# Moving sums of a pooling mixer computed only over the columns that are read, and a share of the last tile's sums formed by VectorE

## The chip, the cores and the metric

The kernel runs as one program on the eight cores of one Trainium2 chip. Each core computes one prompt sequence and sixteen sample sequences; the cores exchange nothing. The metric is the device time of the slowest core in microseconds (us); lower is better.

## What is computed

A two-layer decoder step. Layer 0 mixes tokens with a gated DeltaNet, layer 1 with a causal pooling mixer, and each is followed by a feed-forward block with a short convolution. The change touches the pooling mixer alone:

```python
POOL_WINDOWS = (2, 4, 8, 16)          # one window for each group of 256 channels
def pool_mixer(h, prev, start_pos, w_grp, scale):
    hcat = jnp.concatenate([prev.astype(h.dtype), h], axis=1)      # 15 earlier rows in front
    csum = jnp.cumsum(hcat.astype(jnp.float32), axis=1)
    ...
    for gi, win in enumerate(POOL_WINDOWS):
        wsum = csum[:, off:off + L, lo:hi] - csum[:, off - win:off - win + L, lo:hi]
        cnt = jnp.minimum(win, pos + 1).astype(jnp.float32)[None, :, None]
        pooled = wsum / cnt - hf[..., lo:hi]
        outs.append(jnp.einsum('blc,ce->ble', pooled, w_grp[gi].astype(jnp.float32)))
    out = jnp.concatenate(outs, axis=-1) * scale.astype(jnp.float32)
```

A sample sequence has 8 new tokens and 15 kept ones, a core's prompt 16 + 2048 tokens.

## The kernel before

Channels lie on the 128 partitions in eight blocks (dc 0 to 7), tokens in the columns. The prompt is cut into six tiles of 272, 384, 384, 384, 384 and 256 columns; the last tile also carries the core's samples, 16 x 8 = 128 columns. A tile k passes three stages: A (output projection of layer 0, first feed-forward block), B (the pooling mixer, with the input projection of tile k+2 between its steps) and C (second feed-forward block). The chunk steps of the DeltaNet of a later tile are woven between the steps of A, B and C. Tiles 4 and 5 have no tile k+2, so their stage B holds the mixer alone; tile 4's still has DeltaNet steps of tile 5 woven in, tile 5's has nothing else at all.

Every engine works through its own instructions in program order and waits on semaphores. In the code each engine has a generator for the stage, and slot numbers (m) fix the order within one engine:

- `dve_mix`, slots 0 to 3: VectorE writes the normed input of blocks 6, 7, then 4, 5, then 2, 3, then 0, 1 into `hn` (line 1456), whose first 15 columns hold the tail of the tile before. The samples have their own `hn`, sixteen rows of 15 + 8 = 23 columns.
- `pool_window` (line 1431): GpSimd forms the moving sums by doubling. Level 0 adds a column and its neighbour, level 1 sums two columns apart, level 2 four, level 3 eight. Group gi covers blocks 2gi and 2gi+1 and needs gi+1 levels: window 16 (gi 3) four levels, window 8 three, window 4 two, window 2 one. `WIN_OPS` gives the order: gi 3 first, and within a level both blocks. In the last tile each step is two instructions, prompt (P) then samples (S): 20 + 20 sums. They alternate between two buffers, `s1` and `s2`.
- `dve_means` (line 1482), slots 5, 9, 12 and 14 for gi 3, 2, 1, 0: VectorE divides the sum and subtracts the token, in the last tile four instructions (P, P, S, S) for each group.
- `pe_mix` (line 1506): TensorE maps the pooled blocks, two matmuls per block. `dve_mix` adds the result to the residual (line 1465, "maps" below), at slots 9, 10, 13, 14, 16, 17, 18 and 19 for blocks 6, 7, 4, 5, 2, 3, 0, 1. GpSimd squares the even blocks (line 804) and ScalarE the odd ones; TensorE sums the squares (line 823), ScalarE makes the row factor (lines 833 and 835), VectorE the normed input of the second feed-forward block (line 841), whose matmuls are at line 930 (932 for the samples). The squares of block 6 come right behind gi 1's sums on GpSimd, those of block 4 behind gi 0's.

Two waits of a sum matter below: level 0 of a group overwrites a buffer and so waits for the last level of the group before it (`S["win"], k, g, dc + 2, gi + 1`), and level 1 waits until that group's mean has been read (`S["pl"], k, g, dc + 2`).

Of the kernel before, what the change touches and what calls it, by code (L numbers as in the profile page):

```python
# [9 lines left out]
ALU = mybir.AluOpType  # L10
# [10 lines left out]
WINS = (2, 4, 8, 16)  # L21
# [32 lines left out]
class Banks:  # L54
# [36 lines left out]
    "xh": "the right edge of a normed tile is kept",  # L91

    "sqP": "GpSimd's squares of a block", "sqh": "the squares of head blocks", "hal": "the left edge of a normed tile", "inj": "a sample's state stands before its tokens in PSUM",
    "spl": "a step of the decay factors' split", "h": "a gated tile", "ad": "tap 2 is added to a projection tile", "tl": "a tail is kept", "win": "a step of the window sums", "cpool": "a GpSimd step of a chunk", "iniP": "constants",
}
NW = 7
NSS = 6
# [86 lines left out]
WIN_OPS = [(gi, dc, lev) for gi in (3, 2, 1, 0) for lev in range(gi + 1) for dc in (2 * gi, 2 * gi + 1)]  # L184
# [115 lines left out]
def S8(ap):  # L300
    return ap.rearrange("p (s t) -> p s t", t=8)
# [24 lines left out]
class Program:  # L326
# [1062 lines left out]
    def pool_mix(self, pool, k, m):  # L1389
        S, b, st = self.S, self.b, TILES[k]  # L1390
        if m == 0:
            pool.wait_ge(S["x"], k, "F0", 7)
            pool.e.tensor_copy(out=b["hn"][:, :, 0:15], in_=self.HP[:]).then_inc(*S["win"].mark(k, "halo"))
            pool.wait_ge(S["win"], k, "halo")
        for op, at in zip(WIN_OPS, WIN_AT):
            if at == m:
                self.pool_window(pool, k, *op)
        if m == 17:
            n = st.nP
            pool.e.tensor_copy(out=self.HP[:], in_=b["hn"][:, :, n:n + 15]).then_inc(*S["tl"].mark(k, "M", "P"))  # L1400
        for dc in range(0, 8, 2):
            if MAP_SLOT[dc] + 1 == m:
                self.pool_sq(pool, k, "F1", dc)
        if m == 21:
            self.pool_halo(pool, k, "F1")
# [4 lines left out]
            i = pool.e.tensor_copy(out=mb["new"][:, dc], in_=mb["hn"][:, dc, :].rearrange("p (s w) -> p s w", w=23)[:, :, 8:23])  # L1410
        i.then_inc(*self.S["tl"].mark(k, "M", "S"))

    def pool_window(self, pool, k, gi, dc, lev):
        S = self.S
        for g, kind, off, n, hn, s1, s2, WW in self.mix_segs(k):
            smp = kind == "S"
            sl = (lambda ap, a, z: ap.rearrange("p (s w) -> p s w", w=23)[:, :, a:z]) if smp else (lambda ap, a, z: ap[:, a:z])
            sh, lo = 1 << lev, (1 << (lev + 1)) - 1
            buf = WIN_BUF[gi]
            dst = (s1, s2)[buf[lev]][:, dc % 2, :]  # L1420
            if lev:
                src = (s1, s2)[buf[lev - 1]][:, dc % 2, :]
                pool.wait_ge(S["win"], k, g, dc, lev - 1)
                if lev == 1 and gi < 3:
                    pool.wait_ge(S["pl"], k, g, dc + 2)
            else:
                src = hn[:, dc, :]
                pool.wait_ge(S["xn"], k, "M", dc)
                if gi < 3:
                    pool.wait_ge(S["win"], k, g, dc + 2, gi + 1)  # L1430
            pool.e.tensor_tensor(out=sl(dst, lo, WW), in0=sl(src, lo, WW), in1=sl(src, lo - sh, WW - sh), op=ALU.add).then_inc(*S["win"].mark(k, g, dc, lev))  # L1431

    def act_mix(self, act, k, m):
        S, st, R = self.S, TILES[k], self.ring
# [6 lines left out]
    def dve_mix(self, dve, k, m):  # L1441
        S, b, st, R = self.S, self.b, TILES[k], self.ring
        rs, xT = self.row_factor(k, "M"), self.xT[k % 3]
        if m < 4:
            if st.last:
                dve.wait_ge(S["ldst"], k, "M")
            dve.wait_ge(S["rs"], k, "M")
            for dc in (6 - 2 * m, 7 - 2 * m):
                for g, kind, off, n, hn, s1, s2, WW in self.mix_segs(k):
                    xin, r = xT[:, dc, off:off + n], rs[:, off:off + n]  # L1450
                    if kind == "S":
                        dst = hn[:, dc, :].rearrange("p (s w) -> p s w", w=23)[:, :, 15:23]
                        xin, r = S8(xin), S8(r)
                    else:
                        dst = hn[:, dc, 15:15 + n]
                    i = dve.e.scalar_tensor_tensor(out=dst, in0=xin, scalar=self.vcol("nm1", dc), in1=r, op0=ALU.mult, op1=ALU.mult)  # L1456
                i.then_inc(*S["xn"].mark(k, "M", dc))
        for gi in range(4):
            if MEAN_SLOT[gi] == m:
                self.dve_means(dve, k, gi)  # L1460
        for dc in range(8):
            if MAP_SLOT[dc] == m:
                xv = xT[:, dc, 0:st.NT]
                dve.wait_ge(S["dn"], k, "M", dc)
                dve.e.scalar_tensor_tensor(out=xv, in0=R.of(k, "M", dc)[:, 0:st.NT], scalar=self.vcol("psc", dc), in1=xv, op0=ALU.mult, op1=ALU.add).then_inc(*S["x"].mark(k, "M", dc))
        if F1_NORM <= m < F1_NORM + 4:
            self.dve_norm(dve, k, "F1", "nf1", 2 * (m - F1_NORM))
            self.dve_norm(dve, k, "F1", "nf1", 2 * (m - F1_NORM) + 1)
        if m == F1_NORM + 4:
            self.dve_halo(dve, k, "F1")  # L1470

    def dve_means(self, dve, k, gi):
        S, st = self.S, TILES[k]
        for g, kind, off, n, hn, s1, s2, WW in self.mix_segs(k):
            smp = kind == "S"
            sl = (lambda ap, a, z: ap.rearrange("p (s w) -> p s w", w=23)[:, :, a:z]) if smp else (lambda ap, a, z: ap[:, a:z])
            for dc in (2 * gi, 2 * gi + 1):
                src = (s1, s2)[WIN_BUF[gi][gi]][:, dc % 2, :]
                PL = self.U[k % 3][:, dc, off:off + n]
                first = not smp and st.first  # L1480
                dve.wait_ge(S["win"], k, g, dc, gi)
                dve.e.scalar_tensor_tensor(out=S8(PL) if smp else PL, in0=sl(src, 15, WW), scalar=1.0 / WINS[gi], in1=sl(hn[:, dc, :], 15, WW),
                                           op0=ALU.mult, op1=ALU.subtract).then_inc(*S["pl"].mark(*((k, g, dc, "all") if first else (k, g, dc))))
                if first:
                    t15 = self.b["tmp15"]
                    ic = self.cst[:, C_INVC + gi * 15:C_INVC + gi * 15 + 15]
                    if dc != 6:
                        dve.wait_ge(S["pl"], k, g, dc - 1 if dc % 2 else dc + 3)
                    dve.wait_ge(S["pl"], k, g, dc, "all")
                    dve.e.tensor_tensor(out=t15, in0=src[:, 15:30], in1=ic, op=ALU.mult).then_inc(*S["pl"].mark(k, g, dc, "cnt"))  # L1490
                    dve.wait_ge(S["pl"], k, g, dc, "cnt")
                    dve.e.tensor_tensor(out=PL[:, 0:15], in0=t15, in1=hn[:, dc, 15:30], op=ALU.subtract).then_inc(*S["pl"].mark(k, g, dc))
# [663 lines left out]
```

## Time and profile before

| | us |
|---|---|
| median of 3 runs | 2214.42 (2210.67 to 2217.96) |
| the profiled execution | 2220.36 |
| its span on the slowest core (core 5) | 2218.8 |
| spans of the eight cores | 2201.0 to 2218.8 |

| engine | busy us | share of the span |
|---|---|---|
| TensorE (PE) | 1855.6 | 84% |
| VectorE (DVE) | 1479.3 | 67% |
| ScalarE (ACT) | 1206.5 | 54% |
| GpSimd (POOL) | 922.1 | 42% |

The sums of line 1431 are 140 instructions of GpSimd, 109.0 us of its busy time. A share of the span is an average over stages with different limits; what bounds a stage has to be read in that stage.

### The profile page before, as it was taken

What the parts mean: (1) busy time and instruction counts of PE and PEld (TensorE: products, weight loads), DVE (VectorE), ACT (ScalarE), POOL (GpSimd) and SP (SyncE); (2) the same over time, 40 slices, a digit from 0 to 9 for tenths busy, and PEclk for the clock granted to TensorE, in tenths of its full rate; (3) what the DMA queues carried; (4) which work ended last, traced back from release to release, by engine and by line L of the source; (5) the groups of instructions that cost most, each with busy time, mean ns of one, the idle gap of its engine ahead of it and who ended that gap; (6) DMA issues with size and microseconds to landing.
All of it is one profiled execution on the core that took longest, in us unless ns stands there. A gap on an engine that the chain in (4) does not pass through costs nothing.

```text
span 2218.8 us, 46662 instructions; the slowest of 8 cores (2201.0 to 2218.8 us)
## 1 busy us (share of the span) xinstructions
PE 1855.6 (84%) x14974; PEld 1231.7 (56%) x14974; DVE 1479.3 (67%) x2559; ACT 1206.5 (54%) x2397; POOL 922.1 (42%) x1135
## 2 busy tenths in 40 slices
PE   4667877777888998999898999896998969989497
PEld 2444565645655554665554565564565635468285
DVE  2454667577656777856778856759758667667484
ACT  3434657548537647746647746645754625346173
POOL 3520634345433555432455433442423354523632
PEclk9765899989998999999999999998999979989689
DMA  9991787648998766887565667753444446985254
GB/s 172 152 106 38 157 160 136 137 136 153 188 197 207 148 201 149 179 183 236 145 211 153 176 174 178 192 190 107 148 156 163 151 143 235 304 289 183 95 169 141
DMA packets 112394, 373.77 MB, mean 168 GB/s; under 512 B 12816, under 2 KB 14864, under 8 KB 111376
## 3 DMA queue, kind: packets, MB, share of 16 engines
q1 hardware_dynamic: 83968, 272.12, 37.4%
q0 software_dynamic: 28192, 98.68, 30.0%
q8 instruction: 129, 2.11, 0.4%
q14 instruction: 105, 0.86, 0.1%
HBM read 411.62 MB, written 70.90 MB: 217 GB/s over the span
## 4 chain that ended last, share of the span: by engine, by line
PE 53%; DVE 15%; issue 12%; ACT 9%; DMA 6%; POOL 4%; DVEq 0%; ACTq 0%; SPq 0%; POOLq 0%
PE pb L930 23%; PE pb L1325 12%; DVE arena L1028 6%; PE pb L1735 4%; PE pb L1567 2%; PE pb L932 2%; PE pb L921 2%; PE pb L1722 2%; DMA WS<-wts 2%; DVE U L841 2%; PE pb L823 1%; ACT arena L1824 1%; ACT arena L1238 1%; DVE arena L1902 1%; DMA w<-WS 1%
## 5 line engine op out<-in xcount | busy, mean ns | idle before, releaser
L930 PE MATMUL pb<-U,WS 128*128 128x386 bf16 (+5 forms) x5376 | 984.7, 322 | 56.7 <-DVE arena L1028 37.9
L1028 DVE SCALAR_TENSOR_TENSOR arena<-pb,vecs_sb,arena 128x384 f32<-128x384 f32 (+3 forms) x1428 | 822.0, 601 | 201.1 <-ACT arena L1238 101.8
L930 PEld LDWEIGHTS pb<-U,WS 128*128 128x128 bf16 x5376 | 521.9, 101 | 343.4 <-issue 107.2
L1238 ACT ACTIVATE arena<-pb,vecs_sb 128x384 f32<-128x384 f32 (+2 forms) x528 | 345.2, 659 | 240.8 <-PE pb L930 213.2
L1302 POOL TENSOR_TENSOR arena<-arena 128x384 bf16<-128x384 f32 (+2 forms) x264 | 241.4, 915 | 463.2 <-ACT arena L1252 403.7
L1824 ACT ACTIVATE arena<-pb 128x512 bf16<-128x512 f32 (+1 forms) x461 | 259.9, 581 | 264.7 <-PE pb L1735 175.8
L1325 PE MATMUL pb<-arena,WS 128*128 128x384 bf16 (+1 forms) x2112 | 378.6, 320 | 9.1 <-DMA WS<-w 5.2
L1325 PEld LDWEIGHTS pb<-arena,WS 128*128 128x128 bf16 x2112 | 197.2, 98 | 108.9 <-issue 12.9
L1917 DVE TENSOR_TENSOR arena<-pb,msk 128x512 bf16<-128x512 f32 (+1 forms) x238 | 156.8, 671 | 122.7 <-PE pb L1722 120.5
L717 POOL DMA_DIRECT2D WS<-wts x182 | 105.3, 580 | 269.1 <-PE pb L1325 70.9
L804 POOL TENSOR_TENSOR sqF<-xT 128x384 bf16<-128x384 f32 (+1 forms) x120 | 100.6, 840 | 260.7 <-DVE xT L1361 178.9
L812 ACT ACTIVATE sqF<-xT 128x384 bf16<-128x384 f32 (+1 forms) x120 | 60.0, 502 | 224.8 <-DVE xT L1361 113.6
L1735 PE MATMUL pb<-arena 128*128 128x128 bf16 (+1 forms) x1472 | 148.1, 230 | 37.5 <-DVE arena L1917 17.9
L932 PE MATMUL pb<-U,WS 128*128 128x128 bf16 x896 | 169.5, 235 | 0.0
L1735 PEld LDWEIGHTS pb<-arena 128*128 128x128 bf16 (+1 forms) x1472 | 107.7, 102 | 87.1 <-issue 62.1
L1361 DVE TENSOR_TENSOR xT<-pb,xT 128x384 f32<-128x384 f32 (+1 forms) x96 | 51.6, 538 | 128.6 <-PE pb L1325 127.7
L1252 ACT ACTIVATE arena<-arena 128x384 f32<-128x384 f32 (+2 forms) x264 | 132.8, 503 | 2.3 <-DVE arena L1028 1.7
L1431 POOL TENSOR_TENSOR arena<-arena 128x398 f32<-128x398 f32 (+13 forms) x140 | 109.0, 811 | 30.8 <-DVE arena L1456 19.8
L823 PE MATMUL pb<-sqF,ones_m 128*128 128x384 bf16 (+1 forms) x240 | 67.8, 345 | 47.3 <-POOL sqF L804 39.5
L1722 PE MATMUL pb<-arena 128*128 128x128 bf16 (+1 forms) x808 | 80.5, 228 | 22.4 <-ACT arena L1824 14.3
L891 POOL TENSOR_TENSOR arena<-arena 128x384 f32<-128x384 f32 (+1 forms) x60 | 57.5, 959 | 98.6 <-DVE arena L1028 96.5
L954 ACT ACTIVATE arena<-arena 128x384 bf16<-128x384 f32 (+2 forms) x144 | 69.8, 486 | 52.6 <-POOL arena L891 34.2
(178 smaller groups left out, 2253.7 us busy)
## 6 DMA issues: line engine op xcount, KB each, us to landing
WS<-w SPq DMA_DIRECT2D x264, 512.0 KB, 4.5
WS<-wts POOLq DMA_DIRECT2D x120, 512.0 KB, 8.5
WS<-w SPq DMA_DIRECT2D x130, 352.0 KB, 3.7
w<-WS SPq DMA_DIRECT2D x48, 512.0 KB, 7.1
WS<-wts POOLq DMA_DIRECT2D x62, 352.0 KB, 6.8
w<-WS SPq DMA_DIRECT2D x32, 352.0 KB, 6.0
w<-wts POOLq DMA_DIRECT2D x17, 512.0 KB, 18.8
xT<-xin SPq DMA_DIRECT2D x20, 384.0 KB, 12.3
```

The source lines that it names most:

```text
L930: i = pe.e.matmul(pb[:, 0:nP + H], lhsT=w, rhs=xn[:, 0:nP + H], start=(kc == 0), stop=(kc == 7), skip_group_check=st.last)
L932: i = pe.e.matmul(groups(pb, nP + H, 16, H)[:, :, H:], lhsT=w, rhs=S8(xn[:, nP + H:nP + H + 128]), start=False, stop=(kc == 7), skip_group ...
L1028: return dve.e.scalar_tensor_tensor(out=acc, in0=pb[:, tap:tap + n], scalar=w, in1=acc, op0=ALU.mult, op1=ALU.add)
L1238: act.e.activation(out=self.acc(k, sg, s), in_=pb[:, 2:2 + st.wide(2)], func=AF.Identity, bias=self.vcol(fcb, fc), scale=self.vcol(fcw, 2 ...
L1252: act.e.activation(out=self.gate(k, sg, i), in_=self.acc(k, sg, 2 * i), func=AF.Silu).then_inc(*S["silu"].mark(k, sg, i))
L1302: ins = pool.e.tensor_tensor(out=h[:, 0:st.nP], in0=sa[:, 0:st.nP], in1=acc[:, 0:st.nP], op=ALU.mult)
L1325: ins = pe.e.matmul(pb[:, 0:n], lhsT=w[:, j, :], rhs=b["hT"][:, i, 0:n], start=(i == 0), stop=(i == 21))
L1431: pool.e.tensor_tensor(out=sl(dst, lo, WW), in0=sl(src, lo, WW), in1=sl(src, lo - sh, WW - sh), op=ALU.add).then_inc(*S["win"].mark(k, g, ...
L1722: i = mm(p[0:L, sl(hh)], lhsT=v["LI"][0:L, sl(h)], rhs=idb if lev == 1 else B[0:L, sl(h)], start=True, stop=True)
L1735: i = mm(p[0:L, sl(hh)], lhsT=a[0:L, sl(h)], rhs=c[0:L, sl(h)], start=True, stop=True)
L1824: cp = lambda out, in_, sc=1.0: act.e.activation(out=out, in_=in_, func=AF.Copy, scale=sc)
L1917: tt(out=h3(out[0:L, cs], L), in0=h3(P()[0:L, 0:4 * L], L), in1=m, op=ALU.mult).then_inc(*mark(k, "A", j, "-" + name))
```

## The change

The range over which a level is computed now begins at `lo = 15 + 2*sh - WINS[gi]` instead of `2*sh - 1`, where `sh` is the level's shift. For gi 3 this is the same. For the prompt columns gi 2 begins 8 columns later in each of its levels, gi 1 12 and gi 0 14: 2 x (3 x 8 + 2 x 12 + 14) = 124 columns less in each tile, in 12 instructions. In the sample rows the 22, 20 and 16 columns of gi 2's levels become 14, 12 and 8, the 22 and 20 of gi 1's become 10 and 8, the 22 of gi 0's become 8, each times 16 rows.

In the last tile the samples' sums of gi 3 (8 instructions) and gi 1 (4 instructions) are issued by VectorE: gi 3's in slot 3, behind the last normed block and ahead of gi 3's means in slot 5; gi 1's in slot 10, behind the map of block 6 and ahead of that of block 7. They mark a semaphore of their own, "wid". GpSimd keeps all prompt sums and the samples' sums of gi 2 and gi 0; the first of each of these waits for VectorE's last sum of the group ahead.

```diff
             if at == m:
-                self.pool_window(pool, k, *op)
+                self.window(pool, k, *op, "win")
...
-    def pool_window(self, pool, k, gi, dc, lev):
+    def window(self, e, k, gi, dc, lev, mine):
         S = self.S
         for g, kind, off, n, hn, s1, s2, WW in self.mix_segs(k):
+            if self.sums(g, gi) != mine:
+                continue
             smp = kind == "S"
             sl = (lambda ap, a, z: ap.rearrange("p (s w) -> p s w", w=23)[:, :, a:z]) if smp else (lambda ap, a, z: ap[:, a:z])
-            sh, lo = 1 << lev, (1 << (lev + 1)) - 1
+            sh = 1 << lev
+            lo = 15 + 2 * sh - WINS[gi]
             buf = WIN_BUF[gi]
             dst = (s1, s2)[buf[lev]][:, dc % 2, :]
             if lev:
                 src = (s1, s2)[buf[lev - 1]][:, dc % 2, :]
-                pool.wait_ge(S["win"], k, g, dc, lev - 1)
+                e.wait_ge(S[mine], k, g, dc, lev - 1)
                 if lev == 1 and gi < 3:
-                    pool.wait_ge(S["pl"], k, g, dc + 2)
+                    e.wait_ge(S["pl"], k, g, dc + 2)
             else:
                 src = hn[:, dc, :]
-                pool.wait_ge(S["xn"], k, "M", dc)
+                e.wait_ge(S["xn"], k, "M", dc)
                 if gi < 3:
-                    pool.wait_ge(S["win"], k, g, dc + 2, gi + 1)
-            pool.e.tensor_tensor(out=sl(dst, lo, WW), in0=sl(src, lo, WW), in1=sl(src, lo - sh, WW - sh), op=ALU.add).then_inc(*S["win"].mark(k, g, dc, lev))
+                    e.wait_ge(S[self.sums(g, gi + 1)], k, g, dc + 2, gi + 1)
+            e.e.tensor_tensor(out=sl(dst, lo, WW), in0=sl(src, lo, WW), in1=sl(src, lo - sh, WW - sh), op=ALU.add).then_inc(*S[mine].mark(k, g, dc, lev))
+
+    def sums(self, g, gi):
+
+        return "wid" if g and gi % 2 else "win"
...
                 i.then_inc(*S["xn"].mark(k, "M", dc))
+        if st.last:
+            for op in WIN_OPS:
+                if op[0] == {3: 3, 10: 1}.get(m):
+                    self.window(dve, k, *op, "wid")
...
-                dve.wait_ge(S["win"], k, g, dc, gi)
+                dve.wait_ge(S[self.sums(g, gi)], k, g, dc, gi)
```

## Rows read from the trace of the kernel before

**Rows 1.** Busy times, mixers of tiles 2, 4, 5: length, PE, PEld, DVE, ACT, POOL, clock, DMA.

```profile
1138.00:1170.00 32.00, 28.38 (x156) 15.47 (x154) 28.23 (x47) 16.82 (x34) 27.45 (x31) 0.93 0.53 176
1797.00:1827.00 30.00, 14.70 (x106) 8.99 (x106) 20.17 (x30) 7.41 (x14) 24.62 (x27) 0.60 0.18 57
2072.00:2102.00 30.00, 5.10 (x12) 1.16 (x12) 18.24 (x36) 0.57 (x2) 28.81 (x43) 0.51 0.00 2
```

**Rows 2.** Timeline of GpSimd, tile 5's mixer: start, length, instructions merged, idle before.

```profile
2072.37 23.66 POOL L1431 TENSOR_TENSOR arena<-arena 128x270 f32<-128x270 f32 x36 [4.07 <-DVE arena L1456]
2095.99 1.00 POOL L804 TENSOR_TENSOR sqF<-xT 128x384 bf16<-128x384 f32 x1
2096.96 2.97 POOL L1431 TENSOR_TENSOR arena<-arena 128x270 f32<-128x270 f32 x4
```

**Rows 3.** Timeline of VectorE in the same stretch.

```profile
2071.48 5.29 DVE L1456 SCALAR_TENSOR_TENSOR arena<-xT,vecs_sb,pb 128x256 f32<-128x256 f32 x16 [3.60 <-ACT pb L835]
2080.74 0.61 DVE L1482 SCALAR_TENSOR_TENSOR U<-arena 128x256 bf16<-128x256 f32 x1 [3.97 <-POOL arena L1431]
...
2099.30 2.03 DVE L1482 SCALAR_TENSOR_TENSOR U<-arena 128x256 bf16<-128x256 f32 x3 [0.60 <-POOL arena L1431]
...
2103.12 1.26 DVE L1465 SCALAR_TENSOR_TENSOR xT<-pb,vecs_sb,xT 128x384 f32<-128x384 f32 x2 [0.21 <-PE pb L1506]
```

**Rows 4.** Groups by shape, 2055 to 2110 us: count | busy us, mean ns | idle before.

```profile
L1431 POOL TENSOR_TENSOR arena<-arena 128x352 f32<-128x352 f32 x8 | 6.3, 787 | 0.0
L1482 DVE SCALAR_TENSOR_TENSOR U<-arena 128x256 bf16<-128x256 f32 x8 | 5.9, 732 | 11.8 <-POOL arena L1431 11.8
L1482 DVE SCALAR_TENSOR_TENSOR U<-arena 128x128 bf16<-128x128 f32 x8 | 5.8, 759 | 0.0
...
L1456 DVE SCALAR_TENSOR_TENSOR arena<-xT,vecs_sb,pb 128x256 f32<-128x256 f32 x8 | 3.8, 477 | 3.6 <-ACT pb L835 3.6
...
L1456 DVE SCALAR_TENSOR_TENSOR arena<-xT,vecs_sb,pb 128x128 f32<-128x128 f32 x8 | 2.7, 343 | 0.0
...
L1431 POOL TENSOR_TENSOR arena<-arena 128x128 f32<-128x128 f32 x2 | 0.9, 474 | 0.0
```

**Rows 5.** The same view of 2073 to 2079.8 us, GpSimd while VectorE only norms.

```profile
L1431 POOL TENSOR_TENSOR arena<-arena 128x352 f32<-128x352 f32 x2 | 1.5, 772 | 0.0
L1431 POOL TENSOR_TENSOR arena<-arena 128x320 f32<-128x320 f32 x2 | 1.4, 718 | 0.0
L1431 POOL TENSOR_TENSOR arena<-arena 128x256 f32<-128x256 f32 x2 | 1.3, 647 | 0.0
...
L1431 POOL TENSOR_TENSOR arena<-arena 128x264 f32<-128x264 f32 x2 | 1.3, 626 | 0.0
```

**Rows 6.** The same view of single instructions around 2080.5, 2081.0 and 2098.2 us.

```profile
L1431 POOL TENSOR_TENSOR arena<-arena 128x256 f32<-128x256 f32 x1 | 0.7, 727 | 0.0
L1482 DVE SCALAR_TENSOR_TENSOR U<-arena 128x256 bf16<-128x256 f32 x1 | 0.6, 607 | 4.0 <-POOL arena L1431 4.0
...
L1431 POOL TENSOR_TENSOR arena<-arena 128x256 f32<-128x256 f32 x1 | 0.9, 912 | 0.0
...
L1482 DVE SCALAR_TENSOR_TENSOR U<-arena 128x256 bf16<-128x256 f32 x1 | 0.5, 465 | 0.0
```

**Rows 7.** GpSimd in tile 4's mixer: one row of its timeline, two of its groups.

```profile
1802.74 12.84 POOL L1431 TENSOR_TENSOR arena<-arena 128x392 f32<-128x392 f32 x14
...
L1431 POOL TENSOR_TENSOR arena<-arena 128x396 f32<-128x396 f32 x6 | 4.9, 841 | 0.0
...
L1431 POOL TENSOR_TENSOR arena<-arena 128x384 f32<-128x384 f32 x2 | 2.0, 1002 | 0.0
```

**Rows 8.** GpSimd's groups by shape over the whole span: the gating product.

```profile
L1302 POOL TENSOR_TENSOR arena<-arena 128x384 bf16<-128x384 f32 x176 | 175.7, 998 | 345.8 <-ACT arena L1252 291.4 <-DVE arena L1028 46.6 <-PE pb L1702 7.6
```

**Rows 9.** Columns of rows 1, first matmul of stage C to the clock's rise, cores 5, 1.

```profile
2109.57:2116.80 7.23, 6.92 (x37) 3.80 (x38) 4.83 (x9) 1.30 (x6) 0.00 (x0) 0.50 0.00 0
...
2103.30:2109.20 5.90, 5.55 (x28) 2.72 (x29) 3.99 (x8) 0.99 (x3) 0.00 (x0) 0.50 0.00 0
```

More of the change, by code:

```diff
@@ L93 @@
     "sqP": "GpSimd's squares of a block", "sqh": "the squares of head blocks", "hal": "the left edge of a normed tile", "inj": "a sample's state stands before its tokens in PSUM",
-    "spl": "a step of the decay factors' split", "h": "a gated tile", "ad": "tap 2 is added to a projection tile", "tl": "a tail is kept", "win": "a step of the window sums", "cpool": "a GpSimd step of a chunk", "iniP": "constants",
+    "spl": "a step of the decay factors' split", "h": "a gated tile", "ad": "tap 2 is added to a projection tile", "tl": "a tail is kept", "win": "a GpSimd step of the window sums", "wid": "a VectorE step of the window sums", "cpool": "a GpSimd step of a chunk", "iniP": "constants",
 }
```

## The prediction

> **What bounds the kernel now.** The kernel runs 84% of its span on TensorE, and GpSimd is busy for 42%, so a change that takes work off GpSimd matters only where a stage has nothing else to do. I read the busy times stage by stage first [rows 1]. In tile 2's mixer TensorE has 28.4 of 32 us of work and VectorE 28.2: the sums are hidden (tiles 0, 1 and 3 look the same). In tile 4's mixer GpSimd has 24.6 of 30 us and TensorE 14.7. In tile 5's mixer GpSimd has 28.8 of 30, TensorE 5.1. Second, the timelines of tile 5 [rows 2, 3]: GpSimd forms 36 sums back to back from 2072.37, squares block 6, and ends its last sum at 2096.96 + 2.97 = 2099.93. VectorE waits 11.8 us for it in the means [rows 4]; behind the last mean come the maps, the last of which ends at 2103.12 + 1.26 = 2104.38, then squares, norm and stage C, whose first matmul starts at 2109.57 [rows 9]. So in tile 5 the 40 sums set the end, and each us off them is a us off the kernel until VectorE is late next.
>
> **How the two engines share.** Two readings fix the prices. Alone, VectorE's mean of 256 columns takes 0.465 us; begun while GpSimd adds 128 columns it took 0.607, and the GpSimd sum behind it 0.912 where its twin took 0.727 [rows 6]. Across the stage the means average 0.732 (256 columns) and 0.759 (128 columns) [rows 4], although the norms of these widths, which have one input in PSUM, take 0.477 and 0.343 beside a busy GpSimd and leave it at 0.772 for 352 columns [rows 4, 5]. So an instruction of VectorE with both inputs in SBUF and a sum of GpSimd take turns. I estimate a turn from that: VectorE's instruction ends about its columns at 133 ns per 128 (0.477 - 0.343) after the GpSimd one it waited for, and costs GpSimd 0.185 us for 256 columns, so about 0.05, 0.28 for 128, 352. The Trainium skill states this too (SBUF — State Buffer, section SBUF: two separate sides): the pair of ports that the two share is held for the whole instruction, by whichever starts first. By that sentence a 256-column instruction would cost GpSimd its full 0.465 us, not 0.185; what that gives is a rival below.
>
> **The change, part by part.** Of successive instructions GpSimd overlaps 0.04 us (40 sums have about 28.1 us of durations and fill 26.6), VectorE 0.08 (16 norms fill 5.29 [rows 3], their durations 6.5 [rows 4]).
>
> 1. Twelve sample sums leave GpSimd: 4 of 352 columns at 0.787, 4 of 320 at 0.714 to 0.718, 2 of 256 at 0.647, 2 of 128 at 0.474 [rows 4, 5], less 12 x 0.04: 3.15 + 2.86 + 1.29 + 0.95 - 0.48 = 7.8 us.
> 2. Narrower sums. Samples: gi 2's lose 128 columns in each of 6, gi 0's 224 in each of 2, 1216 in all, at (0.772 - 0.474)/224 = 1.33 ns a column: 1.6 us. Prompt: 124 columns at (0.841 - 0.626)/132 = 1.63 ns [rows 5, 7]: 0.2 us. GpSimd is relieved of 9.6 us.
> 3. The hand-over of gi 3. VectorE can begin only behind its 16 norms, at 2071.48 + 5.29 - 0.08 = 2076.7. GpSimd has its eight prompt sums of gi 3 done at 2077.3 (77.3 from here on, all times without the 2000) and block 4's first prompt sum of gi 2 at 78.2; behind it in GpSimd's order stands block 4's first sample sum, which waits for VectorE's seventh. Everything of GpSimd is queued behind that wait. VectorE's first sum takes its turn behind GpSimd's last of gi 3 and ends at 77.7, its second behind block 4's prompt sum at 78.6; the other six are alone. The trace has no two-input add of these samples on VectorE; I price it like the mean alone (0.465 for 256 columns, so 0.33 to 0.56 for 128 to 352, less 0.08): 2 x 0.46, 2 x 0.39 and one of 0.26 bring the seventh's end to 80.5. GpSimd resumes at 80.6: it stood for 2.4 us. The means of gi 3 start at 80.7, as before at 80.74 [rows 3].
> 4. Gi 2. Eleven sums left: 0.58 us for a prompt sum and 0.56, 0.51, 0.43 for the samples' at 224, 192 and 128 columns, with about 0.5 us for turns of the means: the last ends at 87.1, the means at 88.6.
> 5. Gi 1. GpSimd has only four prompt sums, to 89.7, then squares block 6 (1.00 us with a turn [rows 2]). VectorE maps block 6 (0.53), and forms its four sums, three of them in turns, to 91.5. GpSimd's first sample sum of gi 0 waits for the third; its last sum ends at 93.1. That is 99.9 - 9.6 + 2.4, and 0.4 for turns.
> 6. Now VectorE is late. From 91.5 it owes: map of block 7, four means (0.47 to 0.7), map of block 4, four means beside block 4's squares, maps of 5, 2 and 3: 97.7. Block 0's matmuls wait for block 5's map, as before; they and the last two maps bring 99.2, where it was 104.4. From GpSimd's last sum to the last map it was 4.5 us; it becomes 6.1. **Tile 5's mixer gains 104.4 - 99.2 = 5.2 us.** Squares, norm and stage C follow rigidly.
> 7. Tile 4: 18 sums and the squares fill GpSimd's stretch (14 of them in 12.84 us [rows 7]); 124 columns at 1.63 ns: 0.2 us. Other tiles: zero, hidden behind VectorE's taps and TensorE's projection; if that cover were gone, 0.2 each.
>
> Sum 5.4 us. The profiled execution took 2220.36 us (its span and 1.6 around it), 5.9 above the median 2214.42; it would become 2215.0, the median **2209.0**, a ratio of 0.9976. Since 0.3% (6.6 us) is about what a measurement of this kernel can tell from no change, most of the chance lies on "same".
>
> **Bounds.** The sum of VectorE: from the price above less 0.05 each (a plain add may be shorter than the multiply-and-subtract), 0.6 us better, to the 0.86 us of a mean that waits its turn (between 0.759 and 0.912) [rows 4, 6] in all eight of gi 3, (8 x 0.78 - 3.8) = 2.4 us worse. The clock: TensorE comes back at the half clock (1.2 GHz) and keeps it for 7.2 us on core 5 and 5.9 on core 1 [rows 9]. Half-clock time costs half of itself. If the earlier restart moves that wait by as much as these cores differ or twice that, 0.7 to 1.3 us go or come.
>
> **The rivals.**
> A. *VectorE's sums are dear* (each waits a turn, or strided rows are slow): gain 2.4 less, 2211.4. For: contended means cost 0.73 to 0.76 [rows 4]. Against: GpSimd stands still during six of the eight. Chance 0.1.
> B. *The hand-over costs more than it saves* (the slower side). Place: GpSimd's wait for the seventh sum in gi 3 and the third in gi 1. Each of the twelve sums lengthens either GpSimd's standstill or VectorE's late tail; with 5.4 us to lose it decides from 0.45 us above my mean price, that is from 0.93 us a sum. At 1.2 us a sum the kernel is 12 x 0.72 - 5.4 = 3.2 us slower, 2217.6. For it only the 0.912 of one add on GpSimd; against it the 0.465 alone. Chance 0.04.
> C. *A turn holds the other for the whole instruction.* Four of VectorE's sums fall beside work of GpSimd; each costs 0.28 us more, 1.1 in all: 2210.1. Against: 0.912 - 0.727. Chance 0.06. (The page named above is the one that says so.)
> D. *Sums that begin at column 15 are slow.* The one prompt sum that begins there now, gi 3's last, takes 0.727 for 256 columns where 264 take 0.626 [rows 5, 6], in tile 4 1.002 for 384 against 0.841 for 396 [rows 7]. After the change the last level of gi 2, 1 and 0 begins there too: 6 x 0.1 in tile 5 and 6 x 0.16 in tile 4, 1.6 us given back: 2210.6. Against: the gating product begins at column 0 and is just as slow, 0.998 for 384 [rows 8]; what both have in common is two inputs whose distance is a multiple of 8 columns, which a shift of 1, 2 or 4 isn't. Chance 0.1.
> E. *The change doesn't act*, as something else held the stage: 2214.4. Nothing else is busy there [rows 1]. Chance 0.02.
> F. *More than forecast*, the clock's return sooner and adds shorter: 1.3 + 0.6 more, 2207.1. Chance 0.15.
>
> **The numbers.** The forecast keeps 0.53. The cases lie between 2207.1 and 2211.4 but for B and E; the executions of one kernel scatter from 2210.67 to 2217.96, some 3.6 us to either side, and a median inherits part of it. Range 2203.5 to 2214.5. Faster by over 0.3% needs 6.6 us, which F gives (7.3) and the forecast with a favourable scatter: 0.31. Slower by over 0.3% needs B at more than its price: 0.04. Within 0.3%: 0.65.
>
> **What would show it.** In the changed kernel: twelve sums of VectorE in tile 5, 0.33 to 0.56 us each but for those that wait a turn; GpSimd idle once for about 2.4 us on VectorE at the start of gi 2; 20.7 us from its first sum's start to its last one's end instead of 27.6; from the first norm to the first matmul of stage C 32.9 us instead of 38.1; tile 4's prompt sums at 384 columns near 0.82 (D: near 1.0). The forecast is wrong if the standstill is far from 2.4 us, if VectorE isn't the late one from gi 1 on, or if the clock's return costs or gives more than 1.3 us.

## The result, and the profile after

The kernel after the change takes 2208.06 us (median of 14 runs), the kernel before 2212.46 us in the 14 runs beside them. The ratio is 0.9973, with a 95% interval of 0.9964 to 0.9983: 6.0 us less, between 3.8 and 8.0. The medians, 4.4 us apart, take in every run; the ratio goes by the means of those in which no die ran at a lower clock. Forecast were 2209.0 us and a ratio of 0.9976.

| | before | after |
|---|---|---|
| the profiled execution | 2220.36 us | 2209.55 us |
| its span, slowest core | 2218.8 us (core 5) | 2207.9 us (core 4) |
| tile 5, first norm to first matmul of stage C | 38.09 us | 32.37 us |
| from there to the end | 109.2 us, mean clock 0.91 | 107.4 us, mean clock 0.93 |

The two profiled executions are 10.8 us apart, and only part of that is the change. The length in the third line, called **the stage** from here on, is the better measure: it is 32.36 or 32.37 us on all eight cores (before: 38.08 to 38.09, core 0 with 38.5). It can be read to a few hundredths, where a median of the whole kernel can be read to a few us. The 3.4 us by which the stage starts sooner are mostly not the change's: the cores of one execution start it up to 15 us apart before and 19 us apart after, and the narrowed sums of the earlier tiles are worth 0.4 us at most (item 7 at the end). The 1.8 us behind the stage go with the clock of core 5 in the execution before, 0.91. On its cores 1 to 3, at 0.93, that part takes 106.7 to 106.8 us, and after the change 106.8 to 107.5 on cores 0 to 3, so there the change gains nothing.

Timelines of the kernel after, tile 5 on core 4 (start, length, instructions merged, idle time before and what ended it). GpSimd, against [rows 2]:

```profile
2069.00 17.22 POOL L1434 TENSOR_TENSOR arena<-arena 128x270 f32<-128x270 f32 x24 [4.07 <-DVE arena L1463]
2086.18 0.90 POOL L804 TENSOR_TENSOR sqF<-xT 128x384 bf16<-128x384 f32 x1
2087.05 2.19 POOL L1434 TENSOR_TENSOR arena<-arena 128x256 f32<-128x256 f32 x4
```

VectorE, against [rows 3]:

```profile
2068.12 5.29 DVE L1463 SCALAR_TENSOR_TENSOR arena<-xT,vecs_sb,pb 128x256 f32<-128x256 f32 x16 [3.60 <-ACT pb L835]
2073.32 3.36 DVE L1434 TENSOR_TENSOR arena<-arena 128x352 f32<-128x352 f32 x8
2076.61 2.73 DVE L1493 SCALAR_TENSOR_TENSOR U<-arena 128x256 bf16<-128x256 f32 x4
...
2085.44 2.41 DVE L1434 TENSOR_TENSOR arena<-arena 128x160 f32<-128x160 f32 x4
...
2088.30 1.62 DVE L1493 SCALAR_TENSOR_TENSOR U<-arena 128x256 bf16<-128x256 f32 x4
...
2090.37 1.87 DVE L1493 SCALAR_TENSOR_TENSOR U<-arena 128x256 bf16<-128x256 f32 x4
...
2094.04 1.26 DVE L1476 SCALAR_TENSOR_TENSOR xT<-pb,vecs_sb,xT 128x384 f32<-128x384 f32 x2 [0.21 <-PE pb L1517]
```

GpSimd has 28 sums instead of 40, the last of which ends at 2087.05 + 2.19 = 2089.24, 20.2 us behind the start of the first; before it was 27.6. VectorE forms eight sums of width 16 in 3.36 us and, with GpSimd busy beside it, four of width 4 in 2.41. The last map ends at 2095.30. The rows at 2088.30 and 2090.37 are the four means of gi 1 and of gi 0. One thing is missing: no idle time stands in GpSimd's row of 24 sums, although it must wait for VectorE's seventh sum. The view of groups by shape, cut to single instructions, shows where that wait went. At 2073.5 us, then at 2081.6 us, then at 2085.9 us (count | busy us, mean ns):

```profile
L1434 POOL TENSOR_TENSOR arena<-arena 128x256 f32<-128x256 f32 x1 | 3.3, 3261 | 0.0
L1434 DVE TENSOR_TENSOR arena<-arena 128x352 f32<-128x352 f32 x1 | 0.5, 520 | 0.0
...
L1434 POOL TENSOR_TENSOR arena<-arena 128x256 f32<-128x256 f32 x1 | 0.6, 609 | 0.0
...
L1434 POOL TENSOR_TENSOR arena<-arena 128x256 f32<-128x256 f32 x1 | 0.8, 798 | 0.0
...
L1434 DVE TENSOR_TENSOR arena<-arena 128x160 f32<-128x160 f32 x1 | 0.7, 728 | 0.0
```

GpSimd's eighth prompt sum (width 16, block 7) lasts 3.26 us where its twin of block 6 lasts 0.727. By the profile it began 0.045 us ahead of VectorE's first sum, but seven of VectorE's sums ran at full speed (0.52 us for 352 columns) while GpSimd stood inside its own instruction. Both engines want the ports that they share, and I read this as VectorE holding them. It is the same on all eight cores (3.26 to 3.27). The second row, a prompt sum that now begins at column 15, takes 0.609 us.

### The profile page after: what moved, and what is told of

Its sections match the earlier page's. It is cut to its first block, busy times and chain, and to the rows that moved or that the text cites. A ratio compares the mean times of both kernels' runs of the same rounds, so it can differ in the third digit from the quotient of the medians.

```text
span 2207.9 us, 46667 instructions; the slowest of 8 cores (2188.6 to 2207.9 us)
## 1 busy us (share of the span) xinstructions
PE 1854.9 (84%) x14974; PEld 1230.1 (56%) x14974; DVE 1478.8 (67%) x2571; ACT 1205.8 (55%) x2397; POOL 915.1 (41%) x1123
## 4 chain that ended last, share of the span: by engine, by line
PE 54%; DVE 15%; issue 11%; ACT 9%; DMA 6%; POOL 4%; DVEq 0%; SPq 0%; ACTq 0%; POOLq 0%
PE pb L930 23%; PE pb L1325 11%; DVE arena L1028 6%; PE pb L1746 3%; PE pb L1578 2%; PE pb L921 2%; PE pb L932 2%; DMA WS<-wts 2%; PE pb L1733 2%; DVE U L841 2%; DMA w<-WS 2%; PE pb L823 1%; ACT arena L1835 1%; ACT arena L1238 1%; DVE arena L1913 1%
## 5 line engine op out<-in xcount | busy, mean ns | idle before, releaser
L1746 PE MATMUL pb<-arena 128*128 128x128 bf16 (+1 forms) x1472 | 146.7, 229 | 36.2 <-DVE arena L1928 17.6
L1434 POOL TENSOR_TENSOR arena<-arena 128x384 f32<-128x384 f32 (+19 forms) x128 | 100.8, 819 | 30.3 <-DVE arena L1463 19.8
```

Of the source, the lines that this page charges most:

```text
L1746: i = mm(p[0:L, sl(hh)], lhsT=a[0:L, sl(h)], rhs=c[0:L, sl(h)], start=True, stop=True)
```

## The experiments

Each kernel is the one after the change with one edit. Stage lengths are read as above and agree within 0.04 us over the eight cores of each run (before: but for core 0).

| run | stage, us | GpSimd's last sum ends, us after the first norm | last map ends |
|---|---|---|---|
| before | 38.09 | 28.44 | 32.89 |
| after | 32.37 | 21.12 | 27.17 |
| narrow_only | 34.66 | 25.00 | 29.46 |
| move_only | 35.18 | 24.26 | 29.98 |
| gi3_only | 32.42 | 22.77 | 27.23 |
| gi1_only | 34.59 | 23.34 | 29.40 |
| sums_twice | 37.39 | 26.14 | 32.20 |
| split_sums | 33.52 | 22.26 | 28.32 |
| mult_add | 32.37 | 21.11 | 27.17 |
| shift7 | 32.20 | 20.95 | 27.01 |
| shift7_block7 | 32.28 | 21.02 | 27.09 |
| apart8_width4 | 32.49 | 21.24 | 27.29 |
| tuned | 31.12 | 22.10 | 25.92 |
| tuned_order | 30.98 | 22.29 | 25.79 |

### Which part of the change gives the gain

**narrow_only**: no sum moves.

```diff
-        return "wid" if g and gi % 2 else "win"
+        return "win"
```

> The ranges are narrowed, no sum moves to VectorE. Stage below is tile 5's mixer, from its first norm to the first matmul of stage C: 38.1 us before, 32.4 with the whole change. Theory 1 (GpSimd sets the end of the stage, and each us of its sums counts in full): GpSimd's sums lose 1.8 us, so the stage is 36.3 us, tile 4's mixer 0.2 us shorter, the kernel 2.0 us faster, ratio 0.9991. Rival (sums that begin at column 15 are slower): six sums cost 0.1 us more each, the stage is 36.9 us. Rival (VectorE's order sets the end): the stage stays at 38.1 us.

**move_only**: the ranges stay wide.

```diff
-            lo = 15 + 2 * sh - WINS[gi]
+            lo = 2 * sh - 1
```

> Twelve sample sums move to VectorE, the ranges stay wide. Theory 1: GpSimd is relieved of 7.8 us and gives back its standstill; against the whole change gi 2's wider sample sums cost about 1.0 us on GpSimd and gi 1's about 0.2 us each on VectorE, which is late there: the stage is 34.3 us, the gain 3.8 us, ratio 0.9983. The two parts then add up (1.8 and 3.8 against the 5.7 of both). Rival (the two parts hide each other): the stage is 33 us or less.

**gi3_only** and **gi1_only**: narrowed, and one of the two groups moves (gi1_only has `gi == 1` in this line).

```diff
-        return "wid" if g and gi % 2 else "win"
+        return "wid" if g and gi == 3 else "win"
```

> The ranges are narrowed, and VectorE forms only the samples' sums of width 16; those of width 4 stay on GpSimd. Theory 1, with its second half (from gi 1 on VectorE is the late one, so its four sums of gi 1 buy nothing): VectorE reaches the means of gi 1 sooner, GpSimd's last sum ends about 1.2 us later, and the stage is 31.5 us, 0.9 us shorter than with the whole change. Rival (every sum taken off GpSimd shortens the stage): four sums of about 0.42 us come back, the stage is 34.0 us.

> The ranges are narrowed, and VectorE forms only the samples' sums of width 4; those of width 16 stay on GpSimd. Theory 1 with its second half: GpSimd loses 1.7 us against the kernel with narrowing alone, but VectorE's four sums in turns take as much at the end: the stage is 36.2 us. Rival (every sum taken off GpSimd shortens the stage): 34.6 us.

Measured, with ratios against the kernel before on the same chip: narrow_only 34.66 us, 0.9979 (0.9967 to 0.9990); move_only 35.18 us, 0.9984 (0.9974 to 0.9994); gi3_only 32.42 us, 0.9976 (0.9966 to 0.9987); gi1_only 34.59 us, 0.9995 (0.9959 to 1.003). The four ratios overlap (that of gi1_only is wide by one execution of 2229.45 us); the stages do not. None of the four stages came out as theory 1 had it: 36.3, 34.3, 31.5 and 36.2 us were expected. The 34.6 that the rival gave for gi1_only did come out, but by two misses: the rival set out 1.6 us too high, from the 36.3 expected of narrowing alone, which is 34.66, and from there width 4 brings 0.07. GpSimd's timeline of narrow_only (core 7):

```profile
2061.69 21.00 POOL L1434 TENSOR_TENSOR arena<-arena 128x270 f32<-128x270 f32 x36 [4.07 <-DVE arena L1463]
2082.65 1.00 POOL L804 TENSOR_TENSOR sqF<-xT 128x384 bf16<-128x384 f32 x1
2083.62 2.19 POOL L1434 TENSOR_TENSOR arena<-arena 128x256 f32<-128x256 f32 x4
```

and of gi3_only (core 3):

```profile
2065.40 18.77 POOL L1434 TENSOR_TENSOR arena<-arena 128x270 f32<-128x270 f32 x28 [4.07 <-DVE arena L1463]
2084.14 1.00 POOL L804 TENSOR_TENSOR sqF<-xT 128x384 bf16<-128x384 f32 x1
2085.10 2.19 POOL L1434 TENSOR_TENSOR arena<-arena 128x256 f32<-128x256 f32 x4
```

The 36 sums that took 23.66 us [rows 2] take 21.00 in narrow_only. Three readings follow.

- **Narrowing is the larger part**: 38.09 - 34.66 = 3.43 us, nearly twice the 1.8 that I had expected of this run. One reason is a slip in the expectation: with nothing moved, the samples' sums of width 4 narrow too, 768 columns that the prediction had rightly left out, as they leave GpSimd in the whole change. At its price they are 1.0 us. In the traces gi 2's sums lose 1.33 us, gi 1's 1.32 and gi 0's 0.77 in sum. The other reason is the price of a column. I had taken it between 352 columns at 0.772 us and 128 at 0.474 [rows 4, 5]. But that 128-column row is the last level of width 16, which adds columns eight apart; the sums of 128 columns whose inputs lie two and four apart take 0.41 to 0.43 us where nothing is beside them. (0.772 - 0.41)/224 is 1.6 ns a column, not 1.33, and the 2108 columns that narrow_only saves are 3.4 us at that price.
- **Width 16 is the rest**: 34.66 - 32.42 = 2.24 us. The eight sums leave 4.9 us of GpSimd (item 1 of the prediction), and give back what the ports are held for, the 2.5 us by which the 3.26 exceed 0.727; that leaves 2.4.
- **Width 4 on VectorE is worth nothing**: 32.42 against 32.37 with width 16 moved, 34.66 against 34.59 without. The second half of theory 1 holds in that the four sums buy nothing. It fails in its reason for gi3_only, of which I had expected 31.5 us: there VectorE, free of its 2.41 us, waits for GpSimd and takes turns with it. VectorE's timeline of gi3_only (core 3), its means of gi 1 and gi 0:

```profile
2082.79 0.54 DVE L1493 SCALAR_TENSOR_TENSOR U<-arena 128x256 bf16<-128x256 f32 x1 [0.51 <-POOL arena L1434]
2083.91 2.00 DVE L1493 SCALAR_TENSOR_TENSOR U<-arena 128x256 bf16<-128x256 f32 x3 [0.58 <-POOL arena L1434]
...
2086.36 2.34 DVE L1493 SCALAR_TENSOR_TENSOR U<-arena 128x256 bf16<-128x256 f32 x4
```

The waits for GpSimd's last sums of width 4 are 0.51 + 0.58 us. The eight means take 0.54 + 2.00 + 2.34 us where they took 1.62 + 1.87 in the kernel after, 1.4 us more, as GpSimd's sums and squares stand beside more of them. Together that is 2.5 us and gives the 2.41 back. GpSimd's last sum ends 1.65 us later, but VectorE has no idle time left by then. What one engine is spared here, the other takes.

The two parts sum to 3.43 + 2.91 = 6.34 against 5.72 together: narrowed sums are worth less once they have left GpSimd. move_only is 0.9 us longer than expected. One thing that the expectation left out are gi 0's sums, which take 3.54 us there and 2.19 in the kernel after.

### What one sum of VectorE may cost

**sums_twice**: each sum of VectorE is formed a second time behind the first.

```diff
+            if mine == "wid":
+                e.e.tensor_tensor(out=sl(dst, lo, WW), in0=sl(src, lo, WW), in1=sl(src, lo - sh, WW - sh), op=ALU.add).then_inc(*S[mine].mark(k, g, dc, lev, "once"))
+                e.wait_ge(S[mine], k, g, dc, lev, "once")
```

> The whole change, but VectorE forms each of its twelve sums twice, the second behind a wait for the first. This raises the price of a VectorE sum by its own 0.28 to 0.52 us and a wait of about 0.1. Rival B of the prediction put the break-even at 0.45 us more a sum. Theory 1: seven sums stand in GpSimd's way in gi 3 (7 x 0.55 = 3.9 us more) and four, in turns, in VectorE's late tail (2.0 to 2.5 us more), so the stage is 38.0 to 38.8 us, no shorter than before the change (38.1). If most of that time is hidden behind GpSimd's own work, 34 to 36 us.

The stage is 37.39 us: 5.0 of the 5.7 us are gone again, a little less than expected (38.0 to 38.8). GpSimd's timeline (core 3) shows them as idle time now, 5.49 us on VectorE before block 4's first sample sum:

```profile
2064.77 6.28 POOL L1437 TENSOR_TENSOR arena<-arena 128x270 f32<-128x270 f32 x9 [4.07 <-DVE arena L1466]
2076.54 2.65 POOL L1437 TENSOR_TENSOR arena<-arena 128x224 f32<-128x224 f32 x4 [5.49 <-DVE arena L1437]
```

So rival B's mechanism exists, and little hides it. Twelve second copies of 0.5 us on average (0.29 to 0.86) and their waits cost 5.0 us; the break-even lies a little above them, where B had put it at 0.45 us a sum. The change was clear of it since VectorE's sums were as short as forecast.

### Who holds the ports

Five runs ask why GpSimd's eighth sum waits for seven of VectorE's, where the means and sums before had taken turns [rows 6]. **split_sums** makes every sum of VectorE two instructions of eight rows each; **mult_add** changes their form.

```diff
-            e.e.tensor_tensor(out=sl(dst, lo, WW), in0=sl(src, lo, WW), in1=sl(src, lo - sh, WW - sh), op=ALU.add).then_inc(*S[mine].mark(k, g, dc, lev))
+            o, x, y = sl(dst, lo, WW), sl(src, lo, WW), sl(src, lo - sh, WW - sh)
+            if mine == "wid":
+                e.e.tensor_tensor(out=o[:, 0:8], in0=x[:, 0:8], in1=y[:, 0:8], op=ALU.add)
+                o, x, y = o[:, 8:16], x[:, 8:16], y[:, 8:16]
+            e.e.tensor_tensor(out=o, in0=x, in1=y, op=ALU.add).then_inc(*S[mine].mark(k, g, dc, lev))
```

> The whole change, but each of VectorE's twelve sums is two instructions of eight sample rows (176, 160, 128, 64 columns for width 16, 80 and 64 for width 4). In the changed kernel GpSimd's eighth prompt sum lasts 3.26 us while seven of VectorE's sums run beside it. Theory K (VectorE keeps the shared ports while its next instruction with two SBUF inputs stands ready behind the running one, whatever its length): GpSimd's eighth sum lasts 3.3 us or more. Theory L (only long instructions keep them; one of 176 columns or less lets GpSimd in): it lasts 0.9 to 1.3 us. The stage is 32.4 to 33.0 us under either, as the two engines' work on the ports is the same.

```diff
+            if mine == "wid":
+                e.e.scalar_tensor_tensor(out=sl(dst, lo, WW), in0=sl(src, lo, WW), scalar=1.0, in1=sl(src, lo - sh, WW - sh), op0=ALU.mult, op1=ALU.add).then_inc(*S[mine].mark(k, g, dc, lev))
+                continue
```

> The whole change, but VectorE's twelve sums are issued as a multiply by 1.0 and an add, the form of the means. Theory F (it is the form of the instruction that keeps the ports: plain adds do, multiply-adds don't, as the means let GpSimd in between): GpSimd's eighth prompt sum lasts about 1.2 us. Theories K and L: it stays near 3.3 us. The stage is 32.4 to 33.0 us; each sum alone is the price that I took from the means, 0.46 us for 256 columns, against 0.42 measured for the plain add.

GpSimd's eighth sum and VectorE's beside it, groups by shape of core 4, in split_sums:

```profile
L1438 POOL TENSOR_TENSOR arena<-arena 128x256 f32<-128x256 f32 x1 | 4.3, 4347 | 0.0
L1438 DVE TENSOR_TENSOR arena<-arena 128x176 f32<-128x176 f32 x1 | 0.3, 335 | 0.0
```

and in mult_add:

```profile
L1437 POOL TENSOR_TENSOR arena<-arena 128x256 f32<-128x256 f32 x1 | 3.3, 3267 | 0.0
L1435 DVE SCALAR_TENSOR_TENSOR arena<-arena 128x352 f32<-128x352 f32 x1 | 0.5, 515 | 0.0
```

Neither the length nor the form lets GpSimd in: split, it stands through all sixteen half sums and through the first mean behind them. VectorE's timeline of split_sums (core 4), from the last half sum on:

```profile
2052.87 0.21 DVE L1438 TENSOR_TENSOR arena<-arena 128x64 f32<-128x64 f32 x1
2053.01 0.41 DVE L1497 SCALAR_TENSOR_TENSOR U<-arena 128x256 bf16<-128x256 f32 x1
2054.12 1.95 DVE L1497 SCALAR_TENSOR_TENSOR U<-arena 128x256 bf16<-128x256 f32 x3 [0.69 <-POOL arena L1438]
```

The mean has its uncontended 0.41 us, and GpSimd's sum ends 0.6 us behind it. In the unsplit kernel GpSimd gets in ahead of VectorE's eighth sum. That one waits for the sixth, which ended only 0.12 us before it starts, where the fifth, sixth and seventh start 0.25 us or more, and the half sums of split_sums 0.19 or more, behind what they wait for. So I take it that the eighth did not stand ready; theory K fits both. sums_twice bears it out from the other side: each copy starts 0.10 us behind the sum that it waits for, so no VectorE instruction stands ready behind the first sum, and GpSimd's eighth sum lasts 1.15 us there, not 3.26 (core 4):

```profile
L1437 POOL TENSOR_TENSOR arena<-arena 128x256 f32<-128x256 f32 x1 | 1.1, 1147 | 0.0
L1435 DVE TENSOR_TENSOR arena<-arena 128x352 f32<-128x352 f32 x1 | 0.5, 518 | 0.0
```

The stage of split_sums is 1.15 us longer than after, outside the 33.0 expected: the sixteen half sums last longer in all than the eight whole ones, and GpSimd's eighth sum ends 1.09 us later for it.

The other three change GpSimd's side, with sums that are not the reference's: **shift7** adds, in the last level of the prompt's width 16, columns seven apart for both blocks in every tile, **shift7_block7** for block 7 only, **apart8_width4** columns eight apart in tile 5's second level of width 4.

```diff
+            sh = 7 if lev == 3 and not g else sh
```

> The whole change, but the last level of the prompt's sums of width 16 adds two columns seven apart instead of eight, in every tile, so these sums are of other columns. Theory (a GpSimd add is slower when the distance of its two inputs is a multiple of 8 columns): 0.62 us for 256 columns instead of 0.727, and about 0.83 for 384 instead of 1.00. Rival (it is the start at column 15): 0.727 and 1.00 stay. The stage is 0.1 to 0.2 us shorter under the first.

```diff
+            sh = 7 if lev == 3 and dc == 7 and not g else sh
```

> The whole change, but only block 7's last prompt sum of width 16 adds columns seven apart (other columns than the reference's). Block 6's stays as it was, so VectorE's first sum and GpSimd's eighth meet at the same moment as in the changed kernel, where the eighth lasted 3.26 us. Theory M (what gives way is the slow kind of GpSimd add, whose inputs lie a multiple of 8 columns apart; the fast kind gets its turn behind one VectorE instruction): the eighth lasts about 1.0 us and VectorE's second sum 0.9. Theory K (VectorE keeps the ports while its next instruction stands ready, if it got them first): about 3.15 us.

```diff
+            sh = 8 if gi == 1 and lev == 1 and not g and TILES[k].last else sh
```

> The whole change, but in tile 5 the prompt's second level of width 4 adds columns eight apart instead of two (other columns than the reference's). In the changed kernel this level's second sum on GpSimd meets VectorE's first two sums of width 4, which stand ready one behind the other, and gets in between them (it lasts 0.80 us, VectorE's second sum 0.73). Theory M: being of the slow kind it now lets both pass: 1.1 us or more, VectorE's second sum 0.31. Theory K or none: 0.9 us, VectorE's second sum about 0.83.

Groups by shape, core 4. shift7, GpSimd's eighth sum, and then the one behind it (262 columns):

```profile
L1435 DVE TENSOR_TENSOR arena<-arena 128x352 f32<-128x352 f32 x1 | 0.9, 880 | 0.0
L1435 POOL TENSOR_TENSOR arena<-arena 128x256 f32<-128x256 f32 x1 | 0.6, 637 | 0.0
...
L1435 POOL TENSOR_TENSOR arena<-arena 128x262 f32<-128x262 f32 x1 | 0.9, 903 | 0.0
```

shift7_block7, the eighth sum:

```profile
L1435 POOL TENSOR_TENSOR arena<-arena 128x256 f32<-128x256 f32 x1 | 3.2, 3182 | 0.0
L1435 DVE TENSOR_TENSOR arena<-arena 128x352 f32<-128x352 f32 x1 | 0.5, 515 | 0.0
```

apart8_width4, the level's second sum and VectorE's second sum of width 4:

```profile
L1435 DVE TENSOR_TENSOR arena<-arena 128x160 f32<-128x160 f32 x1 | 0.8, 844 | 0.0
L1435 POOL TENSOR_TENSOR arena<-arena 128x256 f32<-128x256 f32 x1 | 0.8, 804 | 0.0
```

shift7 settles the kind of add: 0.637 us for 256 columns instead of 0.727, and in tile 4 0.865 for 384 columns instead of 0.99. So it is the distance of eight columns that is slow, not the start at column 15. It also moves the meeting of the two engines by a tenth of a us. GpSimd is first now, VectorE's first two sums wait their turn (0.88 and 0.94 us), GpSimd's next one takes 0.28 us more than its usual 0.62, and then GpSimd idles 2.20 us on VectorE: the walk of the prediction, which had 2.4. The stage is 32.20 us, 0.17 less, which is what the two faster adds save (0.09 us each; shift7_block7, with one of them, has 32.28). Who had the ports first hardly mattered. shift7_block7 keeps the meeting and makes the waiting add fast: it waits as long, 3.18 us. apart8_width4 makes the add slow at the other place: it still gets in between, and VectorE's second sum waits 0.12 us longer for it (0.844 against 0.728). Theory M falls in both.

**Open**: why GpSimd gets in between VectorE's first two sums of width 4 (0.798 beside 0.728 us above), although VectorE got the ports first there and its second sum stands ready. Theory K alone would have held it, so it is not the whole rule. Length, form and kind of add are ruled out as what tells the two places apart. Nothing further was tried.

### A shorter stage

gi3_only shows GpSimd and VectorE late together, while ScalarE idles in the stage [rows 1]. **tuned** moves width 16 alone and lets ScalarE square blocks 4 and 6 in tile 5; **tuned_order** also puts a group's prompt sums ahead of its samples' sums.

```diff
+    def act_squares(self, k, sg, dc):
+        return dc % 2 or (sg == "F1" and TILES[k].last and dc in (4, 6))
...
-            if MAP_SLOT[dc] + 1 == m:
+            if MAP_SLOT[dc] + 1 == m and not self.act_squares(k, "F1", dc):
                 self.pool_sq(pool, k, "F1", dc)
```

> Narrowed ranges, VectorE forms the samples' sums of width 16 alone, and in tile 5 ScalarE squares blocks 4 and 6 for the next norm in GpSimd's place. Theory 1 (with the sums of width 4 back on GpSimd, GpSimd sets the end again, so what leaves it counts): 1.0 us less ahead of its last sums, and the last means no longer wait a turn behind block 4's square, 0.5 us: the stage is 30.9 us against 32.4, the kernel 7.2 us faster than before, ratio 0.9967. Rival (VectorE is the late one there too): the stage stays at 32.4 us.

> As the run before, and in tile 5 GpSimd forms a group's prompt sums first and its samples' sums behind them, so that two of the four means of a group can start while GpSimd is still adding. Theory 1: the last prompt means leave VectorE's queue 0.5 us sooner, the stage is 30.4 us. Rival (the order within a group changes nothing, since every mean and every sum takes its turn on the ports anyway): 30.9 us.

GpSimd's timeline of tuned (core 7):

```profile
2065.33 21.21 POOL L1434 TENSOR_TENSOR arena<-arena 128x270 f32<-128x270 f32 x32 [4.07 <-DVE arena L1466]
2086.50 0.48 POOL L1400 COPY HP<-arena 128x120 f32<-128x120 f32 x1
```

The square between the sums is gone, and the stage is 31.12 us (expected 30.9), 1.3 below gi3_only; tuned_order has 30.98 (expected 30.4). The ratios, each from five rounds, are 0.9969 (0.9955 to 0.9983) and 0.9970 (0.9958 to 0.9983), so both beat the kernel before; against the kernel after, by the stage, they are 1.25 and 1.4 us shorter, which the times alone can't tell. What leaves GpSimd counts again once VectorE waits for it; the order within a group is worth 0.14 us of the 0.5 that theory 1 gave it.

## Why the prediction held, point by point

- **What bounds the stage** [rows 1 to 3]: GpSimd's sums, an us for an us until VectorE is late. Shown by narrow_only (GpSimd's last sum 3.44 us sooner, the stage 3.43) and by gi1_only (its last sum another 1.66 us sooner, the stage 0.07).
- **Item 1**, 7.8 us leave GpSimd: the traces of before give 7.7 for the twelve.
- **Item 2**, narrowing 1.8 us of prompt and samples: mis-sized. What stays on GpSimd narrows by 1.33 + 0.77 + 0.08 = 2.2 us. The step that failed is the price of a column, for which I paired a fast add with a slow one.
- **Item 3**, the hand-over: the size is right and the course is not. I let GpSimd finish its eighth sum and block 4's prompt sum and then idle for 2.4 us. There was no idle time; GpSimd stood 2.5 us inside its eighth sum, and formed block 4's prompt sum behind it. Block 4's first sample sum starts 9.0 us after the first norm in the trace, 9.1 in my walk. What I had named as a sign against the forecast, a standstill far from 2.4 us in GpSimd's idle time, would have misled: the wait is in the duration of an instruction.
- **The price of a VectorE sum**: the mean's, 0.46 us for 256 columns, 0.56 for 352. Measured 0.42 and 0.52, near the lower bound that I gave. mult_add has 0.415 and 0.515 too, so it isn't the form; the mean of split_sums has 0.41 as well, and the 0.465 of [rows 6], which I called alone, was not free of its neighbours: GpSimd's add behind it took 0.817 us where its twins take 0.63.
- **Items 4 to 6**: gi 2's last sum 15.35 us after the first norm (forecast 15.6), GpSimd's last sum 21.1 (21.6), from there to the last map 6.05 us (6.1), the stage 32.37 (32.9). VectorE is late from gi 1 on: it has no idle time between 2083.18 and the last two maps, and gi1_only shows that GpSimd's last sum no longer counts.
- **Item 7**, tile 4: its first norm to last map is 26.38 us on cores 0, 1, 3 and 6 before and 26.06 on the others; after, 26.21 on six cores and 25.89 on two: 0.17 us (forecast 0.2). The other tiles were put at zero, and two of them are not: tiles 1 and 2 go from 41.29 us to 41.17 on all cores. move_only has 41.29 and narrow_only 41.17, so it is the narrowing. Whether this 0.24 us reaches the end of the kernel is not shown.
- **The clock**: behind the stage TensorE is at half clock for 7.41 us on core 4, against 7.23 on core 5 before [rows 9]; over the cores it is 6.1 to 8.1 us, against 5.9 to 7.9 before (core 0 aside, which comes back at full clock first). It gave nothing. The mean is 0.5 us longer, which costs about half of that; this is less than the cores of one execution differ by, and less than the 0.7 to 1.3 us that the prediction allowed.

The stage and tile 4 sum to 5.9 us, where I had 5.4 and the times say 6.0 (3.8 to 8.0). The ratio lies in the case that the forecast gave most of the chance, within 0.3%. That the median came within 0.9 us of the forecast is luck in part: the forecast set out from a median before of 2214.42, which is 2212.46 over 14 runs, and its price of a column was too low and that of a VectorE sum too high, which both made the forecast gain too small. Of the rivals, A falls with the short sums, B's mechanism is real with a break-even that the change didn't reach, and D falls with the 0.609 us of a sum that begins at column 15, with tile 4's new ones of 384 columns (0.82 us where nothing is beside them, where D had 1.0) and with shift7. C, that a turn costs GpSimd the whole instruction, falls where the engines alternate: 0.28 us beside a VectorE sum of 0.52 (shift7). The sentence of the Trainium skill behind it (SBUF — State Buffer, section SBUF: two separate sides), that whoever starts first has the pair of ports for the whole instruction and the other fully blocks, is borne out as to blocking where GpSimd stands still. The trace differs in two things: by its start times GpSimd's eighth sum was first and yet had to wait, and what it waited for was a run of seven instructions, in split_sums sixteen half sums and a mean.

## What to carry to other kernels

When work moves from GpSimd to VectorE and both read two inputs from SBUF, count the time on the shared ports, not the engines' idle time: eight sums that took 4.9 us on GpSimd gained 2.2, and four gained nothing, since VectorE, which took them over, was late by then. Look for the wait in the durations as well as in the idle time; a duration that is several times its twin's is a wait. Judge such a change by the length of the stage that it acts on, the same to a few hundredths on every core, and look at what both engines do behind the point of the change: a few us spared on one can come back as waits and turns on the other.

## What the runs showed that I had not expected

- VectorE instructions with two SBUF inputs that stand ready one behind another can keep GpSimd out for all of their run: 3.26 us for a sum of 0.727, 4.35 when the run is longer, 1.15 when VectorE pauses 0.1 us behind the first. In one other place of the kernel they did not, and why is open.
- A GpSimd add of fp32 whose inputs lie eight columns (32 bytes) apart takes 0.727 us for 256 columns, one whose inputs lie seven, four, two or one apart 0.61 to 0.64, each where nothing is beside it.
